# A decoder trunk on eight cores: order, banks and staging around one wait of each stage, and GpSimd adding squares for the norms

**Profile.** The page is one execution under the profiler, slowest core; times in us unless marked ns, Lnnn a source line. Parts: engine busy times, 40 slices in busy tenths (PEclk is TensorE's granted clock), DMA queues, the critical chain, the costliest instruction groups (busy, mean ns, idle before and its releaser), DMA issues.

```text
span 2950.0 us, 44031 instructions; the slowest of 8 cores (2940.0 to 2950.0 us)
## 1 busy us (share of the span) xinstructions
PE 2735.1 (93%) x16743; PEld 1324.3 (45%) x17052; DVE 1563.6 (53%) x1716; ACT 1047.8 (36%) x1674; POOL 629.6 (21%) x758
## 2 busy tenths in 40 slices
PE   6889998899999998999998999989997899988997
PEld 2445544344444444444444455434443444444443
DVE  2854444674364445688257444457534543448852
ACT  3332235443142126444134222544432422364431
POOL 2230000242111000166113200014400100003550
PEclk9999999999999999999999999999998999999998
DMA  8746542587768533435764654338758684424341
GB/s 184 155 92 130 97 86 37 97 145 173 162 134 168 89 66 53 87 65 107 168 178 75 146 97 90 58 52 145 142 110 191 111 165 79 72 66 72 65 95 61
DMA packets 97245, 321.97 MB, mean 109 GB/s; under 512 B 12624, under 2 KB 15184, under 8 KB 96016
## 3 DMA queue, kind: packets, MB, share of 16 engines
q0 software_dynamic: 62064, 225.73, 44.7%
q1 hardware_dynamic: 34976, 93.41, 10.1%
HBM read 497.07 MB, written 30.49 MB: 179 GB/s over the span
## 4 chain that ended last, share of the span: by engine, by line
PE 73%; DVE 10%; issue 5%; POOL 5%; ACT 4%; DMA 1%; SPq 1%; DVEq 0%; POOLq 0%; ACTq 0%
PE PS L334 45%; PE PS L824 9%; PE PS L656 7%; PE PS L341 3%; DVE WU L1280 2%; DVE WU L1277 2%; POOL MR L1787 2%; ACT WU L1096 2%; PE PS L349 1%; PE PS L639 1%; DVE HB L1250 1%; PE PS L336 1%; POOL KVU L1803 1%; DVE RX L1277 1%; POOL KVU L1806 1%
## 5 line engine op out<-in xcount | busy, mean ns | idle before, releaser
L334 PE MATMUL PS<-HB,RING 128*128 128x512 bf16 x6234 | 1464.2, 383 | 70.5 <-DVE WU L1277 21.9
L334 PEld LDWEIGHTS PS<-HB,RING 128*128 128x128 bf16 x6416 | 525.1, 98 | 642.5 <-issue 88.3
L1688 POOL DMA_DIRECT2D RING<-wall x364 | 199.7, 551 | 1846.6 <-PE PS L336 461.7
L1277 DVE SCALAR_TENSOR_TENSOR WU<-PS,PP,WU 128x1023 f32<-128x1023 f32 x352 | 450.5, 1281 | 119.8 <-ACT HF L1171 100.3
L1280 DVE TENSOR_TENSOR WU<-PS,WU 128x1024 f32<-128x1024 f32 (+1 forms) x144 | 176.3, 1224 | 437.9 <-PE PS L334 230.0
L824 PE MATMUL PS<-MR,RING 128*128 128x512 bf16 x1378 | 312.3, 379 | 5.2 <-POOL MR L1787 3.6
L1059 ACT ACTIVATE WU<-PS 128x1024 f32<-128x1024 f32 x128 | 131.2, 1025 | 512.5 <-PE PS L334 256.6
L1280 DVE TENSOR_TENSOR RX<-RX,PS 128x512 f32<-128x512 f32 (+1 forms) x160 | 122.8, 792 | 343.6 <-PE PS L824 126.1
L1166 ACT ACTIVATE WU<-PS,PP 128x1024 f32<-128x1024 f32 x176 | 211.5, 1205 | 252.2 <-POOL MR L1787 106.2
L336 PE MATMUL PS<-HS,RING 128*128 128x64 bf16 x1472 | 285.1, 194 | 0.1
L334 PE MATMUL PS<-MR,RING 128*128 128x512 bf16 x1000 | 244.9, 379 | 1.3
(11 more groups left out here) (242 smaller groups left out, 2496.7 us busy)
## 6 DMA issues: line engine op xcount, KB each, us to landing
RING<-wall POOLq DMA_DIRECT2D x364, 512.0 KB, 6.3
RX<-WU SPq DMA_DIRECT2D x128, 131.5 KB, 8.4
RING<-ckT POOLq DMA_DIRECT2D x32, 512.0 KB, 7.5
RING<-cvN POOLq DMA_DIRECT2D x32, 512.0 KB, 7.9
RX<-xpT SPq DMA_DIRECT2D x16, 512.0 KB, 17.2
xmid<-RX SPq DMA_DIRECT2D x16, 512.0 KB, 7.0
WU<-xmid SPq DMA_DIRECT2D x16, 512.0 KB, 9.6
RX<-xmid SPq DMA_DIRECT2D x16, 512.0 KB, 16.9
```

The lines of the kernel that those rows point to most:

```text
L334: ins = pe.matmul(ps[:, h, :], lhs(kc), rhs(kc)[:, hs(h)], start=(kc == 0), stop=(kc == nk - 1))
L1277: return dve.scalar_tensor_tensor(out=out, in0=in0, scalar=scalar, in1=in1, op0=op0, op1=op1)
L1688: pool.dma_start(out=RING[s][:, :], in_=src).then_inc(*E.up(f"w{s}", name, by=16))
```

**Timings so far.**

| | before |
|---|---|
| time, median of 3 runs | 2954.87 us (lowest 2951.98, highest 3168.72) |
| the profiled execution's own time | 2951.75 us |
| its span on the slowest core | 2950.0 us (cores: 2940.0 to 2950.0) |
| PE busy | 2735.1 us, 93% |
| DVE busy | 1563.6 us, 53% |
| ACT busy | 1047.8 us, 36% |
| POOL busy | 629.6 us, 21% |
| granted TensorE clock, per core | 0.981 to 0.983 |
| share of the chain that ended last | PE 73%, DVE 10%, issue 5%, POOL 5%, ACT 4% |

**Task.**

```python
def rmsnorm(x, g):
    xf = x.astype(jnp.float32)
    y = xf * lax.rsqrt(jnp.mean(xf * xf, axis=-1, keepdims=True) + EPS)
    return (y * g.astype(jnp.float32)).astype(x.dtype)
...
    h = rmsnorm(x, g_mix)
    z = h @ w_in
    ...
    a, new_a = causal_dwconv(a_val * jax.nn.sigmoid(a_gate), buf_a, conv_a_w, conv_a_b)
    y_a = jax.nn.silu(layernorm(a, ln_a_g, ln_a_b)) @ w_a_out
    cb, new_b = causal_dwconv(gc * hb, buf_b, conv_b_w, conv_b_b)
    y_b = (gb * cb) @ w_b_out
    u, v = jnp.split(jax.nn.gelu(uv), 2, axis=-1)
    v = layernorm(v, ln_c_g, ln_c_b)
    y_c = chunk_spatial_gate(u, v, w_s, b_s) @ w_c_out
    pd, new_d = causal_multiscale_pool(xd, buf_d, past)
    pd = jnp.einsum('ntgc,gcd->ntgd', pd.reshape(n, t, N_POOL, D_GROUP_DIM), w_d_grp).reshape(n, t, W_D)
    y_d = (pd * scale_d) @ w_d_out
    g_a, g_b, g_c, g_d = jnp.split(jax.nn.sigmoid(gate_pre), N_BRANCH, axis=-1)
    m = g_a * y_a + g_b * y_b + g_c * y_c + g_d * y_d
    x = x + m @ w_mix_out
    q = (rmsnorm(x, g_xattn) @ w_q).reshape(n, t, X_HEADS, X_HEAD_DIM)
    ...
    x = x + o @ w_xo
    up, new_f = causal_dwconv(rmsnorm(x, g_ffn) @ w_up, buf_f, ffn_conv_w, ffn_conv_b)
    fa, fb = jnp.split(up, 2, axis=-1)
    x = x + (jax.nn.silu(fa) * fb) @ w_down
```

**Patch.** For two of the three norms of a stage (`k` 2 and 3) GpSimd adds the squares of chunks 0 to 5, and for the norm of the next stage's input (`k` 1) those of all eight; TensorE then sums the result and what chunks are left. The order of the four branches in the merge is A, C, D, B (it was A, B, C, D), with banks 6 and 7 exchanged there, the sample's part of the chunk gate comes later in DVE's order, and ScalarE's copies of the sample's feed-forward chunks come one unit later. The stores of the first final norm have two semaphores, one for each half, and its output buffer is laid out by halves. At the start, one ring load goes ahead of the input's first chunk instead of two, two projections begin with the norm instead of three, and the other loads wait for chunk 5 of the second half instead of chunk 3. At the end ScalarE scales three of eight chunks by the gain and GpSimd multiplies them by the factor; DVE makes five.

The core of the diff; every other call of `ones_half` inside a stage gets `G` in the same way (two per norm, except those of `k` 5), and the other uses of banks 6 and 7 in the merge are exchanged like those shown:

```diff
+        BR = (0, 2, 3, 1)
+        ADDED = {1: 7, 2: 5, 3: 5}
         VW = (0, 1, 2, 4)
...
-            def ones_half(P, A, R_, q, k, h):
+            def ones_half(P, A, R_, q, k, h, added=None):
...
-                for c in range(8):
-                    w.wait_ge(*E.at(A, "sq", k, h, c))
-                    ins = pe.matmul(ps, ONES[:, 0, :], SQ[:, c, :], start=(c == 0), stop=(c == 7))
+                c0 = ADDED[k] if added else 0
+                if added:
+                    w.wait_ge(*E.at(added, "sqa", k, h, c0))
+                for c in range(c0, 8):
+                    if c > c0 or not added:
+                        w.wait_ge(*E.at(A, "sq", k, h, c))
+                    ins = pe.matmul(ps, ONES[:, 0, :], SQ[:, c, :], start=(c == c0), stop=(c == 7))
...
-                    begun = 3
+                    begun = 2
                     first = []
-                    for i in range(3):
+                    for i in range(2):
                         name = "zv" if i % 2 else "zg"
...
                     if p == 0 and i == 0:
-                        fixed(6, (q, "bS"), (V, "cuS"))
+                        fixed(7, (q, "bS"), (V, "cuS"))
                     if p == 0 and i == 2:
-                        fixed(7, (q, "gbS"), (V, "ybS"))
-                    bk, col = (6, c * 128 + a * 64) if a < 2 else (7, c * 64)
+                        fixed(6, (q, "gbS"), (V, "ybS"))
+                    bk, col = (7, c * 128 + a * 64) if a < 2 else (6, c * 64)
                     both(pair((q, "b", i), rel), lambda kc: tile(ws, (i % 2) * 8 + kc), hb, 8, PS[:, bk, col:col + 64] if p == 0 else None, hsm).then_inc(*E.up(P, "b", i))
...
-                    group(PS[:, 6, 256 + k * 64:256 + (k + 1) * 64], lambda kc: tile(yw, k * 4 + kc), lambda kc: YS[:, k, kc, :], 4).then_inc(*E.up(P, "yS", o, k))
+                    group(PS[:, 7, 256 + k * 64:256 + (k + 1) * 64], lambda kc: tile(yw, k * 4 + kc), lambda kc: YS[:, BR[k], kc, :], 4).then_inc(*E.up(P, "yS", o, k))
...
-                            fixed(6 + o % 2, (q, "gS", o), (V, "gyS", o))
-                        both(pair((q, "g", o, k), (A, "g", o, k)), lambda kc: tile(gw, (k % 2) * 8 + kc), hb, 8, PS[:, 6 + o % 2, k * 64:(k + 1) * 64] if p == 0 else None, hsm).then_inc(*E.up(P, "g", o, k))
+                            fixed(7 - o % 2, (q, "gS", o), (V, "gyS", o))
+                        both(pair((q, "g", o, k), (A, "g", o, k)), lambda kc: tile(gw, (k % 2) * 8 + kc), hb, 8, PS[:, 7 - o % 2, k * 64:(k + 1) * 64] if p == 0 else None, hsm).then_inc(*E.up(P, "g", o, k))
...
-                        w.wait_ge(*E.at(*((A, "ya", 3), (V, "yb", 3), (V, "yc", 3), (A, "yd", 3))[k]))
+                        w.wait_ge(*E.at(*((A, "ya", 3), (V, "yc", 3), (A, "yd", 3), (V, "yb", 3))[k]))
...
-                        ins = both(pair((q, "y", o, k), (V, "gy", o, k)), lambda kc: tile(yw, k * 4 + kc), lambda kc: Y[k][:, kc, :], 4, PS[:, 6 + o % 2, 256 + k * 64:256 + (k + 1) * 64] if ride else None, lambda kc: YS[:, k, kc, :])
+                        ins = both(pair((q, "y", o, k), (V, "gy", o, k)), lambda kc: tile(yw, k * 4 + kc), lambda kc: Y[BR[k]][:, kc, :], 4, PS[:, 7 - o % 2, 256 + k * 64:256 + (k + 1) * 64] if ride else None, lambda kc: YS[:, BR[k], kc, :])
...
                     if o == 2:
-                        ones_half(P, A, A, q, 2, 0)
+                        ones_half(P, A, A, q, 2, 0, G)
...
                     w.wait_ge(*E.at(P, "dg", c))
+                    if q == 3:
+                        w.wait_ge(*E.at("d_y", 5))
                     act.activation(Y[3][:, c, :], flat("dg", c), AF.Identity, scale=ppc(l, "scale_d", c)).then_inc(*E.up(A, "yd", c))
...
                 w.wait_ge(*E.at(P, "pm"))
-                w.wait_ge(*E.at(V, "ycS") if p == 0 else E.at(V, "yc", 3))
+                w.wait_ge(*E.at(V, "yc", 3))
                 act.activation(STAT[:, :], flat("pm"), AF.Square).then_inc(*E.up(A, "msq"))
...
+                def sample_chunks(g, n):
+                    w.wait_ge(*E.at(P, "upS", 4 * g + n - 1))
+                    w.wait_ge(*E.at("d_hfx", q))
+                    for a in range(2):
+                        src = PS[:, 6 + g % 2, 0:n * 128].rearrange("p (n a s t) -> p n a s t", n=n, a=2, s=NS)[:, :, a, :, :]
+                        act.copy(HFX[:, a * 22 + 4 * g:a * 22 + 4 * g + n, :, 2:6], src).then_inc(*E.up(A, "upS", g))
+
                 for u in range(22):
...
+                        if p == 1 and a == 0 and u % 4 == 0 and u:
+                            sample_chunks(u // 4 - 1, 4)
...
-                    if p == 1 and (u % 4 == 3 or u == 21):
-                        g, n = u // 4, u % 4 + 1
-                        w.wait_ge(*E.at(P, "upS", u))
-                        w.wait_ge(*E.at("d_hfx", q))
-                        for a in range(2):
-                            src = PS[:, 6 + g % 2, 0:n * 128].rearrange("p (n a s t) -> p n a s t", n=n, a=2, s=NS)[:, :, a, :, :]
-                            act.copy(HFX[:, a * 22 + 4 * g:a * 22 + 4 * g + n, :, 2:6], src).then_inc(*E.up(A, "upS", g))
+                    if p == 1 and u == 21:
+                        sample_chunks(5, 2)
...
                         act.activation(HB[:, c, :], X[:, c, :], AF.Square).then_inc(*E.up(A, "sq", 4, 0, c))
+                        if c < 3:
+                            w.wait_ge(*E.at(A, "sq", 4, 0, c))
+                            act.activation(X[:, c, :], X[:, c, :], AF.Identity, scale=PPt[:, NL * PPL + c:NL * PPL + c + 1]).then_inc(*E.up(A, "xg", c))
                     w.wait_ge(*E.at(V, "dnS"))
...
                     if q == 3:
-                        w.wait_ge(*E.at("d_y", 5))
+                        w.wait_ge(*E.at("d_y0", 5))
                     stt(Y[1][:, c, :], W(src, T, 15), 1.0 / (2 << c), W(b, T, 15), ALU.mult, ALU.subtract).then_inc(*E.up(V, "pd", c))
...
                     dve.tensor_copy(Y[1][:, c, :], W(2 + c)).then_inc(*E.up(V, "cvc", c))
-                    if p == 0 and c == 0:
-                        sample_conv(0)
...
+                    if q == 3:
+                        w.wait_ge(*E.at("d_y", 5))
...
-                    if p == 0 and c == 1:
-                        sample_conv(1)
-                if p == 0:
-                    w.wait_ge(*E.at(A, "uSg"))
-                    for c in range(4):
-                        stt(STAT[:, c * 64:(c + 1) * 64].rearrange("p (s t) -> p s t", s=NS), PS[:, 6, 256 + c * 64:256 + (c + 1) * 64].rearrange("p (s t) -> p s t", s=NS), ppc(l, "ln_c_g", c), BSS[:, l, c:c + 1, :].broadcast_to([128, NS, TS])).then_inc(*E.up(V, "sbS"))
-                    w.wait_ge(*E.at(V, "sbS"))
-                    tt(YS[:, 2, :, :], STAT[:, 0:256].rearrange("p (c n) -> p c n", c=4), SGU[:, :, :], ALU.mult).then_inc(*E.up(V, "ycS"))
-
+                    if p == 0 and c in (1, 3):
+                        sample_conv(c // 2)
...
                 if p == 0:
+                    w.wait_ge(*E.at(A, "uSg"))
+                    if q == 2:
+                        w.wait_ge(*E.at("d_hao", 1))
+                    for c in range(4):
+                        stt(SGM[:, c * 64:(c + 1) * 64].rearrange("p (s t) -> p s t", s=NS), PS[:, 6, 256 + c * 64:256 + (c + 1) * 64].rearrange("p (s t) -> p s t", s=NS), ppc(l, "ln_c_g", c), BSS[:, l, c:c + 1, :].broadcast_to([128, NS, TS])).then_inc(*E.up(V, "sbS"))
+                    w.wait_ge(*E.at(V, "sbS"))
+                    tt(YS[:, 2, :, :], SGM[:, :].rearrange("p (c n) -> p c n", c=4), SGU[:, :, :], ALU.mult).then_inc(*E.up(V, "ycS"))
                     sample_conv(2)
...
                     w.wait_ge(*E.at(A, "r", 4, 0))
-                    for c in range(8):
+                    for c in range(3, 8):
                         stt(X[:, c, :], X[:, c, :], PPt[:, NL * PPL + c:NL * PPL + c + 1], STAT[:, :], ALU.mult, ALU.mult).then_inc(*E.up(V, "h", 4, c))
-                    settled()
+                    w.wait_ge(*E.at(G, "h", 4, 2))
                     norm_sample(A, V, 4, PPt[:, NL * PPL:NL * PPL + 8])
...
-            for n in loads[:2]:
-                load(n)
-            issued[0] = 2
+            load(loads[0])
+            issued[0] = 1
             pool.memset(HALF[:, :], -0.5).then_inc(*E.up("pool_pro", "half"))
...
             pool.tensor_copy(IDB[:], IDF[:]).then_inc(*E.up("pool_pro", "id"))
-            w.wait_ge(*E.at("d_zb3", 0))
+            w.wait_ge(*E.at("d_zb0", 0))
+            load(loads[1])
+            issued[0] = 2
+            w.wait_ge(*E.at("d_zb5", 0))
             while issued[0] < SLOTS:
...
+                def add_squares(k, h, free):
+
+                    w.wait_ge(*E.at(*free))
+                    acc = STAT[:, hs(h)]
+                    for c in range(1, ADDED[k] + 1):
+                        w.wait_ge(*E.at(A, "sq", k, h, c))
+                        if c > 1:
+                            w.wait_ge(*E.at(G, "sqa", k, h, c - 1))
+                        out = SQ[:, c, :] if c == ADDED[k] else acc
```

(59 more changed lines are left out.)

**Effect.** The edit cost 1.5% of the run time.

| | before | changed |
|---|---|---|
| median | 2955.14 us (2951.65 to 3168.72) | 3034.35 us (3000.03 to 3385.24) |
| ratio, with its 95% interval | | 1.0152 (1.0105 to 1.0199) |
| spans of the cores, profiled execution | 2940.0 to 2950.0 us | 2939.7 to 3027.2 us |
| granted TensorE clock per core, same execution | 0.981 to 0.983 | 0.949 to 0.981 |

The changed kernel is slower by 1.5%; 2907 us was forecast. The ratio leaves out executions in which one die is over 1% behind the other or the time is over 1.5% above the kernel's fastest, four of the changed kernel's six; the other two, 3000.03 and 3003.85 us, hold late cores as well. So the eight cores have to be read first. The list of cores of the changed kernel in the profiled execution: span and mean granted clock.

What follows compares the result with a forecast made beforehand. TensorE, busy for 93% of the span, was taken as the bound. Terms of 26 + 12 + 8 + 4 + 3 + 2 = 55 us were cut to 48 for uncovered waits, giving 2907 us, range 2888 to 2928.

Steps and rivals of the forecast that it cites:

- The 122 matmuls that leave TensorE: Sums of squares in the norms: 122 matmuls of 512 columns fewer, 0.215 us each, save 26 us.
- GpSimd's adds are hidden and cost nothing: GpSimd's float adds, about 1.2 us per 512 columns: seven end near 745.5 us, before sum at 751.8; five mostly fit.
- The other side: Slower, chance 0.03: adds late for the sum, 3 to 4 us in 22 halves, up to 80 us, near 2980 us.
- The fourth stage's wait: TensorE's 15.2 us wait, with DVE held by the final norm's stores; needing only the first half's gains 12 us.
- The branch order: In the merge, the new order takes away most of 12.4 us behind the last short-conv product, say 8 us.
- the sample's part, moved behind the chunk gate: Sample work moved behind the chunk gate takes away most of a 6.3 us wait, say 4 us.
- The start: TensorE waited 18.3 us for squares of arriving data; one weight load fewer in front gains 3 us.
- The end: Three of eight final products go to GpSimd, which gains 2 us.

**Why the prediction was wrong.**

**The outcome has two causes, and the main one is GpSimd's adds.** The adds of squares that it was given cost more than the matmuls they save. With the short sums kept and the adds left out, the median undisturbed core took 2900.7 us; with the adds, as changed, 2950.2 us, so they cost 49.5 us, and the shorter sums save 25.6 us (2926.3 us with whole sums and no adds). The other parts of the change bring 19 us, and a core ends at 2950 us against 2945.5 us before: no gain, where 48 us were forecast. The second is TensorE's clock on pairs of cores, as the slowest core is the time. The one execution of the changed kernel without a late core took 2962.4 us, 0.3% above the kernel before; the rest of the 1.5% is late cores. In 14 of its 21 executions pairs were late by some 25 to 90 us at most, and where this was traced they had stretches of about 160 us at a granted clock of 0.81, some 30 us each; the kernel before had such late pairs in 1 of 41. In 6 more a whole die was late, its slowest core by over 110 us, which the kernel before has as well, in 16 of 41. The adds have a part in the second cause too: put into the kernel before with their short sums and nothing else, they brought late pairs in 3 of 6 executions where that kernel had them in 1 of 17 on the same chip.

**The 122 matmuls that leave TensorE, 26 us: about right.** 25.6 us were measured by the median core with nothing else altered, 21 us in two more executions, 17 to 20 us by the slowest core.

**That GpSimd's adds are hidden and cost nothing: this step failed.** The prediction asked whether the adds end before TensorE's sum starts, and they did, but for one wait of 4.6 us on core 0. It did not ask what else ran at that time. DVE's scaling of the first half has both tensor inputs in SBUF, and took 8.1 to 10.8 us for eight chunks beside the adds against 5.4 us; TensorE then waited for DVE, 29 us more in all than before (17.2 - 5.8, 9.9 and 7.7 us). With the adds of the second halves held until DVE had scaled the first, the scaling took 5.39 us again and a core 2919.0 us, 31 us less than changed. A wait also costs what the clock does after it. Core 0 took 2896.7 us with short sums and no adds at a mean clock of 0.984, and 2939.7 us as changed at 0.981: of these 43 us the waits are 29 + 4.6 = 34 us, and the lower clock some 10 us, an estimate (2939.7 x 0.019 = 56 us lost against 2896.7 x 0.016 = 46 us). The Trainium skill, SBUF — State Buffer, section "Who interferes with whom", says that a DVE `tensor_tensor` with both inputs in SBUF contends with GpSimd's reads, and one with at most one SBUF input outside the 2-port modes does not. The traces agree: the two-input product went from 0.69 to 1.38 us beside the adds, the residual add from PSUM stayed at 1.22 us.

**The other side, adds that come late for TensorE's sum, 3 to 4 us in each of 22 half norms: the right suspect by the wrong road.** The adds did eat the gain, at 2.3 us per half (49.5 us over 22). But the prediction put the price down to the sum's wait, where the trace shows 4.6 us in all; that its 80 us lie within a factor of two of the price is luck.

**The fourth stage's wait, 15 us for the final norm's stores to land, 12 us to be gained: too large.** Without adds the lead over the kernel before, by the median of the eight cores, grew by 7 us there (from 16.0 us at the final norm to 23.2 us at the next norm). The wait went from one place to several: with the stores' second half and the queue still ahead, cores waited 5.3 to 10.0 us for the same release or 4.0 to 13.5 us for the copies that the convolution reads, which stand behind the 16 stores in the same queue.

**The branch order, 8 us, and the sample's part, moved behind the chunk gate, 4 us: together 9 us without adds.** The first and third stages' branches won 4.5 and 4.3 us, the second stage's none. The order was to take away TensorE's wait for DVE's last short-conv product, and that wait of 3.81 us stayed. The trace shows another product behind it. Timelines of core 0 of the changed kernel, DVE's and TensorE's, to be set beside a wait of 3.81 us at 196.73 us before:

```profile
188.64 1.23 DVE L1296 TENSOR_TENSOR MR<-PS,RX 128x1024 bf16<-128x1024 f32 x1 [0.17 <-DVE RX L1293]
189.78 0.41 DVE L1296 TENSOR_TENSOR MR<-PS,SGM 128x256 f32<-128x256 f32 x1
...
190.45 1.01 PE L336 MATMUL PS<-HB,RING 128*128 128x512 bf16 x2 [3.81 <-DVE MR L1296]
```

The matmul is the first of the gates (`HB` is the gate's operand; a branch product would read `MR`), so no branch's product is waited for. Its part for the sample tokens goes into the bank that the sample's product of 189.78 us reads, bank 6 before and bank 7 now: the change exchanged the two on both sides, and the release stayed the same whatever branch comes next.

**The start, 3 us: 5.7 us were won** by the second half's norm, by the median core without adds. **The end, where GpSimd makes three of the eight last products, 2 us: it has the wrong sign.** Five products on DVE took 12.41 us beside GpSimd's three, eight alone 9.66 us, by the same collision; from the last norm of a stage to the end the kernel without adds lost 5 us of its lead.

**The clock was taken as given.** No term of the sum and no part of the range stood for cores that lose a fifth of their clock. The kernel before shows a whole die late in 16 of 41 executions, and one of its three first times, 3168.72 us, was in the table; the late pairs that set the changed kernel's time it shows in 1 of 41, so its profile gave little sign of them. The range's upper end, 2928 us, lies below the 2962.4 us of the one execution without late cores as well: the program's own loss takes the time out of the range.

**What to carry to other kernels.**

Work moved to an idle engine is not free if that engine's reads meet another's: look not only at whether the moved work ends in time, but at what runs beside it and how many SBUF inputs that has; here a later start of the same adds was worth 31 us. A reordering removes a wait only if the same instruction waits for nothing else, so follow the release of each bank that it writes as well as its data. On all cores of a chip read the spans and clocks of each core before the median: two results, the program's and the clock's, can lie in one number.

**What the runs showed of the hardware.**

A pair of cores (2 and 3, or 0 and 1) had a granted clock of 0.81 over about 160 us, each at the same time of its program, while the other pair of the same die stayed near 1.00 in the same windows with TensorE as busy; from 200 to 361 us of the changed kernel cores 2 and 1, both of one die, were busy for 161.00 of 161.00 us, at 0.81 and 1.00. The Trainium skill, TensorE: Matmul & The Clock Gate, section "Seeing it yourself", tells of a peak-current limiter that takes the whole die to 13/16, which is 0.8125, once three of its cores run dense matmuls. The level agrees with the traces, and the whole die with some executions: in the one of 3385.24 us cores 4 to 7 had mean clocks of 0.813 to 0.819. But it does not always follow: here it was two of four cores, on a die whose four cores all ran dense matmuls, and six cores of the chip did so at full clock. The measurement decides.

In the two traces of the changed kernel each stretch began 4 to 6 us after the clock had come back from 1.2 to 2.4 GHz, with TensorE busy since. A step alone is not enough, as the other cores made the same ones and kept their clock; nor does one always stand right ahead, as in the trace with held-back adds a pair fell to 0.81 over 100 us after one. The same program, the kernel before, had late cores in 1 of 6 executions in one group of runs and 10 of 17 in another.
